# Expert weights of a MoE loaded and multiplied by kind (gates of a pair, then ups) rather than by expert

## The chip, the cores and the metric

The kernel runs on one core of a Trainium2 chip. The metric is the device time of one execution in microseconds. A profiled execution gives a span a little shorter than that time; all moments below are microseconds from the start of this span.

## The reference, cut to what matters

One inference step of a decoder trunk of two layers, in float32, for 256 prompt tokens and 64 sample tokens (320 together, D = 1024). Layer 0 mixes with a gated DeltaNet and a short convolution, layer 1 with a dilated attention. Each layer is followed by a hierarchical mixture of experts, and this is where the change lies:

```python
def hier_moe(h, w_rg, b_rg, w_re, b_re, w_gate, w_up, w_down):
    ...
    for gi in range(N_GROUPS):      # 4 groups of 8 experts, d = 1024, f = 256
        hid = jax.nn.silu(jnp.einsum('td,edf->tef', x, w_gate[gi])) * jnp.einsum('td,edf->tef', x, w_up[gi])
        y = y + jnp.einsum('tef,efd->td', hid * gate[:, gi, :, None], w_down[gi])
```

Every token goes to two experts of one group. Each expert has three matrices of 1024 x 256 (gate, up) and 256 x 1024 (down) in float32, 1 MiB each: 96 MiB of expert weights per layer.

## The kernel before

The experts of a layer are taken in 16 pairs (`PAIRS`), k = 0 to 15; two pairs are a quad. For an expert there are 64 slots for tokens (`SLOTS`). Matmuls with `perm` (lines 1761 to 1767, `gather`) bring the tokens of a quad's four experts into `hg`, transposed. For each pair TensorE then does, in this order (`first_pass`):

- `gate_up(k)`, line 1799: the product of the two experts' tokens with their gate and up matrices. The 1024 rows of contraction are eight chunks c. In a chunk there is one matmul for each expert w of the pair, 512 columns wide (256 of gate, 256 of up); expert 0 writes PSUM rows 0 to 63, expert 1 rows 64 to 127, so that the two use different halves of the array's columns. It needs four loads, the gates and ups of both experts.
- half of the gathers of the next quad, then `turn(k)` (line 1806), which transposes the hidden values after ScalarE's silu and VectorE's product, then the other gathers and, after odd pairs, the slots' gates (line 1779).
- `down(k)`, line 1821, with the down matrices; its result goes through ScalarE and VectorE to SBUF.

The first 14 pairs' results (`FAR`) are scattered by POOL into a DRAM tensor `combine` (line 1166). When all have arrived, POOL loads the prompt's rows of it (line 1174), adds the two copies (1178), TensorE transposes the sums (`fold`, lines 1838 and 1841), and POOL does the same for the sample tokens (lines 1182, 1185), after `fold(0)`. `fold(0)` stands on TensorE ahead of `down(15)`, `fold(2)` after it. `fold_rows[0]` lies in `hg`.

The weights come through SP's DMA queue in program order. There are six buffers of 2 MiB ("twins", `NX`), of two loads each: some in the tensor `ring`, some in `arena`. Pair k uses three of them, j = 0, 1, 2; they are those that pair k - 2 had. `wait_slot` holds the queue until the buffer's former user is done:

```python
            k, j = USER[(n - unit_of[f"moe{l}"]) // 2]
            sp.wait_ge(moe["gate_up" if j < 2 else "down"], PAIRS * l + k + 1)
```

`expert_parts(k)` says what lies in the twins: gate and up of the pair's first expert in twin 0, gate and up of the second in twin 1, both downs in twin 2. A second routine (`expert_pass`) serves experts with more than 64 tokens; it runs only if a flag is set, and no row of it is in this trace.

Of the kernel before, what the change touches and what calls it, by code (L numbers as in the profile page):

```python
# [25 lines left out]
P = 128  # L26
D = 1024
C = D // P
# [13 lines left out]
NG, NE, DE = 4, 8, 256  # L42
HD = 64
SLOTS = 64
# [7 lines left out]
PAIRS, QUADS = NG * NE // 2, NG * NE // 4  # L52
# [50 lines left out]
def trunk_program(nc, I, O):  # L103
# [11 lines left out]
    with ExitStack() as ctx:  # L115
        def sb(name, shape, dt=F32):
            return ctx.enter_context(nc.sbuf_tensor(name, shape, dt))

        def sem(name):
            return ctx.enter_context(nc.semaphore(name))  # L120
# [40 lines left out]
        perm = sb("perm", [P, 2, 3, QS], F32R)  # L161
# [115 lines left out]
        hg = arena[:, HG_AT:HG_AT + 2 * C * QS].rearrange("p (u c s) -> p u c s", u=2, c=C)  # L277
# [4 lines left out]
        sg, hid, hidT = [moe_small[:, DE * i:DE * i + DE] for i in range(3)]  # L282
# [15 lines left out]
        bank = [banks[:, 512 * i:512 * i + 512] for i in range(NBANK)]  # L298
# [368 lines left out]
        def full(eng, k):  # L667

            eng.wait_ge(bank_full[bank_at[k]], turn_at[k])
# [24 lines left out]
        def twin(s):  # L694

            return ring[:, s:s + 2, :] if s < R else \
                arena[:, EXTRA_AT[(s - R) // 2]:EXTRA_AT[(s - R) // 2] + 2 * U].rearrange("p (w n) -> p w n", w=2)
# [7 lines left out]
        for n in range(nunit):  # L705
            for l in range(2):
                if unit_of[f"moe{l}"] <= n < unit_of[f"moe{l}"] + 96:
                    p = n - unit_of[f"moe{l}"]
# [12 lines left out]
        def twin_at(k, j):  # L721

            return 3 * k + j
# [15 lines left out]
        def out_tile(l, m):  # L739

            return tile_of["oh1" if l else "oh", m]
# [97 lines left out]
        def after(eng, who, name):  # L839

            s, order = ORDER[who]
            eng.wait_ge(s, order[name] + 1)
# [30 lines left out]
        def claim(pe, k):  # L873

            for x in (k, k + 1) if k in wide_tiles else (k,):
# [2 lines left out]
                        after(pe, who, name)  # L878


        PASS = ("perm", "gathered", "even", "odd", "slot_gate", "gate_taken", "gate_up", "silu", "hid", "turned", "hidT",
                "down", "y_hi", "y_lo", "turned_perm", "permT", "spread", "tmp", "added", "squared", "paired", "summed", "scaled", "y_turned")
        moe = {k: sem(f"moe_{k}") for k in PASS}
        more = [{k: sem(f"more{l}_{k}") for k in PASS + ("next",) + tuple(f"twin{i}" for i in range(NX))} for l in range(2)]

# [21 lines left out]
        def wait_slot(sp, n):  # L907

            l = 1 if n >= unit_of["moe1"] else 0
            if slot_of[n] >= R and n >= unit_of["moe0"] and (before[n] is None or before[n] < unit_of["moe1"] <= n) \  # L910
                    and (l == 0 or slot_of[n] // 2 != 4):
                if l == 0:
                    after(sp, "dve", ("s", 1))
                    if slot_of[n] // 2 == NX - 1:
                        full(sp, out_tile(0, C - 1))
                else:
                    after(sp, "dve", ("sout", NB - 1))
                    after(sp, "act", ("aout", NB - 1))
            n = before[n]
            if n is None:  # L920
                return
            for l, name in enumerate(("in", "qkv")):
                if 0 <= n - unit_of[name] < SPLIT_UNITS[l]:
                    after(sp, "dve", ("lo", l, 2 * (n - unit_of[name]) + 1))
                    return
            if n in unit_tile:
                full(sp, unit_tile[n])
                return
            l = 0 if n < unit_of["qkv"] else 1
            k, j = USER[(n - unit_of[f"moe{l}"]) // 2]  # L930
            sp.wait_ge(moe["gate_up" if j < 2 else "down"], PAIRS * l + k + 1)

        gate_v = I["w_exp_gate"].rearrange("l g e (p c) f -> (l g e) p (c f)", p=P)
        up_v = I["w_exp_up"].rearrange("l g e (p c) f -> (l g e) p (c f)", p=P)
        down_v = I["w_exp_down"].rearrange("l g e (p f) d -> (l g e) p (f d)", p=P)
# [10 lines left out]

        def expert_parts(k):

            return [(gate_v, 2 * k), (up_v, 2 * k), (gate_v, 2 * k + 1), (up_v, 2 * k + 1), (down_v, 2 * k), (down_v, 2 * k + 1)]

        def expert_twin(l, k, j):

            n = unit_of[f"moe{l}"] + 2 * twin_at(k, j)
            return twin(slot_of[n]), [(unit_loaded[slot_of[n + w]], 16 * load_no[n + w]) for w in range(2)]

        def spare_twin(l, k, j):

            return twin(slot_of[unit_of[f"moe{l}"] + 2 * ((3 * k + j) % NX)])

        def spare_loaded(S, i, k, j):  # L960

            return S[f"twin{(3 * k + j) % NX}"], 32 * (3 * PAIRS // NX) * i + 32 * ((3 * k + j) // NX + 1)
# [17 lines left out]
        GU_BANKS = (0, 1)  # L980
# [8 lines left out]
        def gathered_next(k):  # L989

            return k // 2 + 1, 2 * (k % 2)
# [32 lines left out]
        def _(sp):  # L1024
            def load(n, src, width=256):
                wait_slot(sp, n)
                sp.dma_start(slot(n, width), src).then_inc(unit_loaded[slot_of[n]], 16)

            def load_experts(l, first, end):
                base = unit_of[f"moe{l}"]  # L1030
                for x in range(first, end):
                    k, j = USER[x]
                    for w, (view, e) in enumerate(expert_parts(k)[2 * j:2 * j + 2]):
                        n = base + 2 * x + w
                        wait_slot(sp, n)
                        sp.dma_start(place_of(n), view[NG * NE * l + e])\
                          .then_inc(unit_loaded[slot_of[n]], 16)
# [240 lines left out]
        def _(pe):  # L1278
# [473 lines left out]
            def first_pass(l):  # L1752
# [31 lines left out]
                def gate_up(k):  # L1784
                    q, h = divmod(k, 2)
                    if k >= 2:
                        pe.wait_ge(moe["hidT"], PAIRS * l + k - 1)
                    weights = []
                    for w in range(2):
                        x, loaded = expert_twin(l, k, w)  # L1790
                        for s, n in loaded:
                            pe.wait_ge(s, n)
                        weights.append(x.rearrange("p w (c f) -> p c w f", c=C))
                    for c in range(C):
                        if h == 0:
                            pe.wait_ge(moe["odd" if c // 2 % 2 else "even"], 2 * QUADS * l + 2 * q + c // 4 + 1)
                        for w in range(2):
                            s0 = P * h + SLOTS * w
                            ins = pe.matmul(bank[GU_BANKS[h]][SLOTS * w:SLOTS * w + SLOTS, :].rearrange("p (w f) -> p w f", w=2),  # L1799
                                            hg[:, q % 2, c, s0:s0 + SLOTS], weights[w][:, c], start=(c == 0), stop=(c == C - 1))  # L1800
                    ins.then_inc(moe["gate_up"], 1)

                def turn(k):
                    pe.wait_ge(moe["hid"], PAIRS * l + k + 1)
# [56 lines left out]
                for k in range(PAIRS):  # L1861
                    gate_up(k)
                    q, j = gathered_next(k)
# [52 lines left out]
            def expert_pass(S, l, i):  # L1916
# [36 lines left out]
                def gate_up(q, h):  # L1953
                    k = 2 * q + h
                    pe.wait_ge(S["gate_taken"], QUADS * i + q + 1)
                    weights = []
                    for w in range(2):
                        pe.wait_ge(*spare_loaded(S, i, k, w))
                        weights.append(spare_twin(l, k, w).rearrange("p w (c f) -> p c w f", c=C))
                    for c in range(C):  # L1960
                        if h == 0:
                            pe.wait_ge(S["odd" if c // 2 % 2 else "even"], 2 * QUADS * i + 2 * q + c // 4 + 1)
                        for w in range(2):
                            s0 = P * h + SLOTS * w
                            ins = pe.matmul(bank[0][SLOTS * w:SLOTS * w + SLOTS, :].rearrange("p (w f) -> p w f", w=2),
                                            hg[:, q % 2, c, s0:s0 + SLOTS], weights[w][:, c], start=(c == 0), stop=(c == C - 1))
                    ins.then_inc(S["gate_up"], 1)

                def turn(k):
# [40 lines left out]
                for q in range(QUADS):  # L2010
                    for h in range(2):
                        k = 2 * q + h
# [1176 lines left out]
```

## Time and profile before

| what | value |
|---|---|
| median of 3 executions | 1146.91 us (1144.91 to 1150.45) |
| the profiled execution: time, span | 1151.72 us, 1149.9 us |
| TensorE busy, of the span | 91% |
| TensorE's granted clock, mean | 0.959 of full speed |
| TensorE's weight loads busy (beside matmuls) | 59% |
| VectorE, ScalarE, POOL busy | 35%, 26%, 10% |
| moved in all | 332.15 MB, mean 289 GB/s |
| expert products of layer 0 | 348.85 to about 589.5 us |
| expert products of layer 1 | 881.03 to about 1122.0 us |

A matmul of float32 appears as two instructions, so counts in the trace are twice the program's. The busy share of TensorE counts overlapping matmuls once and is not a share of its peak. The granted clock 1.0 is 2.4 GHz and 0.5 is 1.2 GHz.

### The profile page before, as it was taken

What the parts mean: (1) busy time and instruction counts of PE and PEld (TensorE: products, weight loads), DVE (VectorE), ACT (ScalarE), POOL (GpSimd) and SP (SyncE); (2) the same over time, 40 slices, a digit from 0 to 9 for tenths busy, and PEclk for the clock granted to TensorE, in tenths of its full rate; (3) what the DMA queues carried; (4) which work ended last, traced back from release to release, by engine and by line L of the source; (5) the groups of instructions that cost most, each with busy time, mean ns of one, the idle gap of its engine ahead of it and who ended that gap; (6) DMA issues with size and microseconds to landing.
All of it is one profiled execution on the core that took longest, in us unless ns stands there. A gap on an engine that the chain in (4) does not pass through costs nothing. (4 is left out here: it accounts for less than half of the span.)

```text
span 1149.9 us, 16144 instructions
## 1 busy us (share of the span) xinstructions
PE 1049.1 (91%) x6620; PEld 673.8 (59%) x6620; DVE 406.6 (35%) x948; ACT 295.8 (26%) x584; POOL 119.8 (10%) x164
## 2 busy tenths in 40 slices
PE   6899999997999999988967999889999999888975
PEld 3699778774765444434436999555666444444424
DVE  3575453761262211111135333565235211111115
ACT  2574111230141111101115443555122111101104
POOL 1402000431010000000122002000010000000030
PEclk9899999998989999999978999999998999999997
DMA  9985222768965999999993444899840999999961
GB/s 320 334 296 167 74 74 74 248 236 292 338 256 237 421 420 421 420 422 420 410 328 97 147 147 152 306 351 354 326 176 21 422 420 421 421 420 420 421 275 50
DMA packets 101548, 332.15 MB, mean 289 GB/s; under 512 B 8622, under 2 KB 43502, under 8 KB 74838
## 3 DMA queue, kind: packets, MB, share of 16 engines
q1 hardware_dynamic: 91076, 304.87, 69.1%
q0 software_dynamic: 9424, 23.14, 6.0%
q10 hardware_dynamic: 962, 2.98, 0.8%
q8 instruction: 57, 0.93, 0.3%
q14 instruction: 29, 0.24, 0.1%
HBM read 319.86 MB, written 26.42 MB: 301 GB/s over the span
## 5 line engine op out<-in xcount | busy, mean ns | idle before, releaser
L1799 PE MATMUL bank<-arena 128*64 128x512 f32 x768 | 229.2, 601 | 16.7 <-DMA arena<-in_w_exp_up_dram 8.4
L1799 PEld LDWEIGHTS bank<-arena 128*64 128x64 f32 x768 | 74.2, 138 | 125.0 <-issue 124.9
L2091 ACT ACTIVATE arena<-bank 128x512 f32<-128x512 f32 (+6 forms) x161 | 79.8, 526 | 191.5 <-PE bank L1767 48.0
L1821 PE MATMUL bank<-ring,scratch 128*64 128x512 f32 x512 | 123.1, 625 | 1.3 <-issue 1.3
L1799 PE MATMUL bank<-ring,arena 128*64 128x512 f32 x256 | 114.5, 601 | 6.2 <-DMA arena<-in_w_exp_up_dram 6.2
L2479 DVE SCALAR_TENSOR_TENSOR scratch<-scratch,gslot,bank 128x256 f32<-128x256 f32 x32 | 21.7, 677 | 236.1 <-ACT scratch L2341 236.1
L1291 PE MATMUL bank<-hTh,wh 128*128 128x320 f32 x304 | 96.3, 317 | 7.4 <-DVE hTl L2530 6.5
L1327 PE MATMUL bank<-hT,ring 128*128 128x320 f32 x352 | 98.0, 435 | 0.6 <-issue 0.6
L1293 PE MATMUL bank<-hTh,wl 128*128 128x320 f32 x304 | 95.3, 314 | 0.0
L1292 PE MATMUL bank<-hTl,wh 128*128 128x320 f32 x304 | 95.3, 314 | 0.0
L1327 PEld LDWEIGHTS bank<-hT,ring 128*128 128x128 f32 x352 | 65.9, 190 | 27.5 <-issue 1.3
L1761 PE MATMUL bank<-perm,htokh 128*128 128x256 f32 x256 | 74.6, 312 | 1.5 <-DVE mod L2476 1.0
L1821 PEld LDWEIGHTS bank<-ring,scratch 128*64 128x64 f32 x512 | 35.8, 143 | 63.7 <-issue 61.5
L2341 ACT ACTIVATE scratch<-bank 128x256 f32<-128x256 f32 x32 | 12.3, 384 | 231.7 <-PE bank L1799 231.7
L1761 PE MATMUL bank<-perm,htokl 128*128 128x256 f32 x256 | 68.9, 290 | 0.0
L1761 PEld LDWEIGHTS bank<-perm,htokh 128*128 128x128 f32 x256 | 50.8, 198 | 26.1 <-issue 22.7
L1291 PEld LDWEIGHTS bank<-hTh,wh 128*128 128x128 f32 x304 | 58.3, 192 | 8.3 <-DVE hTl L2530 6.8
L1799 PEld LDWEIGHTS bank<-ring,arena 128*64 128x64 f32 x256 | 34.7, 138 | 42.9 <-issue 42.9
L1292 PEld LDWEIGHTS bank<-hTl,wh 128*128 128x128 f32 x304 | 58.4, 192 | 0.1
L1293 PEld LDWEIGHTS bank<-hTh,wl 128*128 128x128 f32 x304 | 58.3, 192 | 0.0
L1166 POOL DMA_INDIRECT combine<-farA,rows_of x20 | 19.6, 978 | 335.2 <-DVE farA L3021 280.0
L1761 PEld LDWEIGHTS bank<-perm,htokl 128*128 128x128 f32 x256 | 51.0, 199 | 0.0
(355 smaller groups left out, 1478.6 us busy)
## 6 DMA issues: line engine op xcount, KB each, us to landing
ring<-in_w_exp_down_dram SPq DMA_DIRECT2D x64, 1024.0 KB, 18.2
arena<-in_w_exp_gate_dram SPq DMA_DIRECT2D x48, 1024.0 KB, 16.2
arena<-in_w_exp_up_dram SPq DMA_DIRECT2D x48, 1024.0 KB, 18.4
ring<-in_w_ada_dram SPq DMA_DIRECT2D x44, 1024.0 KB, 8.8
ring<-in_w_exp_gate_dram SPq DMA_DIRECT2D x16, 1024.0 KB, 16.7
ring<-in_w_exp_up_dram SPq DMA_DIRECT2D x16, 1024.0 KB, 18.5
ring<-in_w_in_even_dram SPq DMA_DIRECT2D x14, 1024.0 KB, 9.4
ring<-in_w_qkv_odd_dram SPq DMA_DIRECT2D x8, 1024.0 KB, 13.6
```

What stands on the lines that cost most here:

```text
L1166: pool.indirect_dma_start(combine[l].ap(), bass.IndirectOffsetOnAxis(rows_of[:, k:k + 1], 0), far_rows(k), None, bounds_check=2 * T - 1, o ...
L1291: pe.matmul(out, a[0], b[0], start=start, stop=False)
L1292: pe.matmul(out, a[0], b[1], start=False, stop=False)
L1293: return pe.matmul(out, a[1], b[0], start=False, stop=stop)
L1327: ins = pe.matmul(B(k)[:, 0:T], w, rhs(c), start=(c == 0), stop=(c == C - 1))
L1761: pe.matmul(out, x[:, t, P * c:P * c + P], perm[:, q % 2, t, :], start=(t == 0 and x is htokh), stop=False)
L1799: ins = pe.matmul(bank[GU_BANKS[h]][SLOTS * w:SLOTS * w + SLOTS, :].rearrange("p (w f) -> p w f", w=2), hg[:, q % 2, c, s0:s0 + SLOTS], we ...
L1821: ins = pe.matmul(bank[2 + d][rows, :], hidT[:, P * f + SLOTS * w:P * f + SLOTS * w + SLOTS], x[:, w, D * f + 512 * d:D * f + 512 * d + 51 ...
L2091: return act.activation(dst, src, ACT.Copy)
L2341: act.activation(sg, bank[GU_BANKS[k % 2]][:, 0:256], ACT.Silu).then_inc(moe["silu"], 1)
L2479: return dve.scalar_tensor_tensor(out, a, s, b, op0, op1, **kw)
```

## The change

The twins' content is changed: twin 0 holds the gates of both experts, twin 1 the ups of both. `gate_up(k)` becomes two runs: it waits for the gates and multiplies by them over all eight chunks, signals a new semaphore `moe_gate`, then waits for the ups and multiplies by them. Each matmul is 256 columns wide, and there are 32 of them where there were 16. `wait_slot` now releases twin 0 at `moe_gate`, twin 1 at `moe_gate_up`, twin 2 at `moe_down`. ScalarE and VectorE still wait for `moe_gate_up`.

```diff
-            sp.wait_ge(moe["gate_up" if j < 2 else "down"], PAIRS * l + k + 1)
+            sp.wait_ge(moe[("gate", "gate_up", "down")[j]], PAIRS * l + k + 1)
...
-            return [(gate_v, 2 * k), (up_v, 2 * k), (gate_v, 2 * k + 1), (up_v, 2 * k + 1), (down_v, 2 * k), (down_v, 2 * k + 1)]
+            return [(view, 2 * k + w) for view in (gate_v, up_v, down_v) for w in range(2)]
...
                     if k >= 2:
                         pe.wait_ge(moe["hidT"], PAIRS * l + k - 1)
-                    weights = []
-                    for w in range(2):
-                        x, loaded = expert_twin(l, k, w)
+                    for kind, done in enumerate(("gate", "gate_up")):
+                        x, loaded = expert_twin(l, k, kind)
                         for s, n in loaded:
                             pe.wait_ge(s, n)
-                        weights.append(x.rearrange("p w (c f) -> p c w f", c=C))
-                    for c in range(C):
-                        if h == 0:
-                            pe.wait_ge(moe["odd" if c // 2 % 2 else "even"], 2 * QUADS * l + 2 * q + c // 4 + 1)
-                        for w in range(2):
-                            s0 = P * h + SLOTS * w
-                            ins = pe.matmul(bank[GU_BANKS[h]][SLOTS * w:SLOTS * w + SLOTS, :].rearrange("p (w f) -> p w f", w=2),
-                                            hg[:, q % 2, c, s0:s0 + SLOTS], weights[w][:, c], start=(c == 0), stop=(c == C - 1))
-                    ins.then_inc(moe["gate_up"], 1)
+                        for c in range(C):
+                            if h == 0 and kind == 0:
+                                pe.wait_ge(moe["odd" if c // 2 % 2 else "even"], 2 * QUADS * l + 2 * q + c // 4 + 1)
+                            for w in range(2):
+                                s0 = P * h + SLOTS * w
+                                ins = pe.matmul(bank[GU_BANKS[h]][SLOTS * w:SLOTS * w + SLOTS, DE * kind:DE * kind + DE],
+                                                hg[:, q % 2, c, s0:s0 + SLOTS], x[:, w, DE * c:DE * c + DE],
+                                                start=(c == 0), stop=(c == C - 1), skip_group_check=(kind > 0))
+                        ins.then_inc(moe[done], 1)
```

The rest of the diff makes the same change in `expert_pass`.

On SP's queue, at the first loads of layer 0 that wait for a buffer of an earlier pair (pairs 2 and 3; each row is a load with what it waits for), there stood before:

```order
L1036 DMA arena<-in_w_exp_gate_dram 128x2048 [waits moe_gate_up]
L1036 DMA arena<-in_w_exp_up_dram 128x2048 [waits moe_gate_up]
L1036 DMA arena<-in_w_exp_gate_dram 128x2048 [waits moe_gate_up]
L1036 DMA arena<-in_w_exp_up_dram 128x2048 [waits moe_gate_up]
L1036 DMA ring<-in_w_exp_down_dram 128x2048 [waits moe_down] x2
L1036 DMA ring<-in_w_exp_gate_dram 128x2048 [waits moe_gate_up]
L1036 DMA ring<-in_w_exp_up_dram 128x2048 [waits moe_gate_up]
L1036 DMA arena<-in_w_exp_gate_dram 128x2048 [waits moe_gate_up]
L1036 DMA arena<-in_w_exp_up_dram 128x2048 [waits moe_gate_up]
L1036 DMA ring<-in_w_exp_down_dram 128x2048 [waits moe_down] x2
```

and now there stand:

```order
L1036 DMA arena<-in_w_exp_gate_dram 128x2048 [waits moe_gate] x2
L1036 DMA arena<-in_w_exp_up_dram 128x2048 [waits moe_gate_up] x2
L1036 DMA ring<-in_w_exp_down_dram 128x2048 [waits moe_down] x2
L1036 DMA ring<-in_w_exp_gate_dram 128x2048 [waits moe_gate] x2
L1036 DMA arena<-in_w_exp_up_dram 128x2048 [waits moe_gate_up] x2
L1036 DMA ring<-in_w_exp_down_dram 128x2048 [waits moe_down] x2
```

The same bytes in the same buffers; the order of kinds in a pair is gate, gate, up, up, and the first two wait for `moe_gate`.

On TensorE at the end of layer 0 (the product `gate_up(15)`, the transposes `turn(15)`, `fold(0)`, `down(15)` at line 1821, `fold(1)`, `fold(2)`) there stood before, one line for each matmul of `gate_up(15)`, of which the last two are shown:

```order
L1799 MATMUL bank<-ring,arena 64x512
L1799 MATMUL bank<-arena 64x512
L1806 MATMUL bank<-const,scratch 128x128 x2
L1838 MATMUL bank<-const,arena 128x128 x8
L1821 MATMUL bank<-ring,scratch 64x512 x8
L1838 MATMUL bank<-const,farA 128x128 x8
L1841 MATMUL bank<-const,arena 128x64 x8
```

and now, with its products at line 1797:

```order
L1797 MATMUL bank<-ring,arena 64x256 x16
L1797 MATMUL bank<-arena 64x256 x16
L1805 MATMUL bank<-const,scratch 128x128 x2
L1837 MATMUL bank<-const,arena 128x128 x8
L1820 MATMUL bank<-ring,scratch 64x512 x8
L1837 MATMUL bank<-const,farA 128x128 x8
L1840 MATMUL bank<-const,arena 128x64 x8
```

Only the product itself changes, into 16 matmuls with the gates and 16 with the ups; what stands around it keeps its order.

## Rows read from the trace of the kernel before

**Rows 1.** The profile's page: moved GB/s in 40 slices; one row of issues

```profile
GB/s 320 334 296 167 74 74 74 248 236 292 338 256 237 421 420 421 420 422 420 410 328 97 147 147 152 306 351 354 326 176 21 422 420 421 421 420 420 421 275 50
ring<-in_w_exp_down_dram SPq DMA_DIRECT2D x64, 1024.0 KB, 18.2
```

**Rows 2.** Windows: length, busy PE, PEld, DVE, ACT, POOL (count), PEclk, DMA share, GB/s

```profile
352.00:354.00 2.00, 2.00 (x12) 0.62 (x10) 0.00 (x0) 0.00 (x0) 0.00 (x0) 1.00 0.00 0
880.00:886.00 6.00, 6.00 (x49) 2.75 (x50) 1.92 (x6) 0.76 (x1) 0.00 (x0) 1.00 0.00 0
888.00:890.00 2.00, 2.00 (x18) 1.94 (x17) 0.68 (x1) 0.84 (x2) 0.00 (x0) 1.00 0.60 98
1050.00:1080.00 30.00, 26.97 (x161) 13.11 (x160) 5.22 (x11) 3.32 (x7) 1.92 (x2) 1.00 1.01 419
```

**Rows 3.** First product of layers 0 and 1: start, us, engine, line, tile

```profile
348.85 7.09 PE L1799 MATMUL bank<-arena 128*64 128x512 f32 x32
881.03 7.09 PE L1799 MATMUL bank<-arena 128*64 128x512 f32 x32
```

**Rows 4.** Timeline of SP's issues in layer 1: start, us, line, tile and source

```profile
888.16 0.33 SPq L1036 DMA_DIRECT2D arena<-in_w_exp_gate_dram  x1
894.56 0.80 SPq L1036 DMA_DIRECT2D ring<-in_w_exp_down_dram  x2
915.77 0.33 SPq L1036 DMA_DIRECT2D arena<-in_w_exp_gate_dram  x1
...
1034.01 0.33 SPq L1036 DMA_DIRECT2D arena<-in_w_exp_gate_dram  x1
...
1065.08 0.33 SPq L1036 DMA_DIRECT2D arena<-in_w_exp_gate_dram  x1
...
1091.21 0.80 SPq L1036 DMA_DIRECT2D ring<-in_w_exp_down_dram  x2
```

**Rows 5.** TensorE's waits, layer 1: total us, times, longest us

```profile
PE bank L1799 <- DMA ring<-in_w_exp_up_dram: 8.3, 5, 2.0
PE bank L1799 <- DMA arena<-in_w_exp_up_dram: 3.8, 4, 1.1
```

**Rows 6.** Timeline of TensorE, then of POOL, at the end of layer 1

```profile
1104.43 0.61 PE L1799 MATMUL bank<-arena 128*64 128x512 f32 x1 [0.50 <-DMA ring<-in_w_exp_up_dram]
1115.75 1.30 PE L1838 MATMUL bank<-const,arena 128*128 128x128 f32 x8 [2.62 <-POOL arena L1178]
1116.98 5.08 PE L1821 MATMUL bank<-ring,scratch 128*64 128x512 f32 x16
...
1101.41 1.14 POOL L1174 DMA_DIRECT2D arena<-combine  x2 [7.68 <-issue]
1113.36 2.33 POOL L1178 TENSOR_TENSOR arena<-arena 128x1024 f32<-128x1024 f32 x1 [9.76 <-DMA arena<-combine]
```

**Rows 7.** Timeline of TensorE, then of POOL, at the end of layer 0

```profile
598.34 1.11 PE L1841 MATMUL bank<-const,arena 64*128 64x64 f32 x8 [7.75 <-POOL arena L1185]
...
571.35 0.58 POOL L1174 DMA_DIRECT2D arena<-combine  x1 [7.43 <-issue]
580.85 2.34 POOL L1178 TENSOR_TENSOR arena<-arena 128x1024 f32<-128x1024 f32 x1 [7.14 <-DMA arena<-combine]
```

**Rows 8.** Timeline: two steps of the product, then two gather matmuls

```profile
451.45 0.59 PE L1799 MATMUL bank<-ring,arena 128*64 128x512 f32 x1
451.88 0.59 PE L1799 MATMUL bank<-ring,arena 128*64 128x512 f32 x1
451.88 0.14 PEld L1799 LDWEIGHTS bank<-ring,arena 128*64 128x64 f32 x1 [0.26 <-issue]
451.92 0.14 PEld L1799 LDWEIGHTS bank<-arena 128*64 128x64 f32 x1
...
1081.12 0.28 PE L1761 MATMUL bank<-perm,htokh 128*128 128x256 f32 x1
1081.24 0.28 PE L1761 MATMUL bank<-perm,htokl 128*128 128x256 f32 x1
```

More of the change, by code:

```diff
@@ L878, in claim @@
                         after(pe, who, name)
-        PASS = ("perm", "gathered", "even", "odd", "slot_gate", "gate_taken", "gate_up", "silu", "hid", "turned", "hidT",
+        PASS = ("perm", "gathered", "even", "odd", "slot_gate", "gate_taken", "gate", "gate_up", "silu", "hid", "turned", "hidT",
                 "down", "y_hi", "y_lo", "turned_perm", "permT", "spread", "tmp", "added", "squared", "paired", "summed", "scaled", "y_turned")
@@ L1955, in gate_up @@
                     pe.wait_ge(S["gate_taken"], QUADS * i + q + 1)
[L1956 to L1966, printed above, removed]
+                    for kind in range(2):
+                        x = spare_twin(l, k, kind)
+                        pe.wait_ge(*spare_loaded(S, i, k, kind))
+                        for c in range(C):
+                            if h == 0 and kind == 0:
+                                pe.wait_ge(S["odd" if c // 2 % 2 else "even"], 2 * QUADS * i + 2 * q + c // 4 + 1)
+                            for w in range(2):
+                                s0 = P * h + SLOTS * w
+                                ins = pe.matmul(bank[0][SLOTS * w:SLOTS * w + SLOTS, DE * kind:DE * kind + DE],
+                                                hg[:, q % 2, c, s0:s0 + SLOTS], x[:, w, DE * c:DE * c + DE],
+                                                start=(c == 0), stop=(c == C - 1), skip_group_check=(kind > 0))
                     ins.then_inc(S["gate_up"], 1)
```

## The prediction, made before the change was run

> **What bounds the kernel now.** I read the page's 40 slices first. The GB/s row stands at 420 to 422 in slices 14 to 19 and 32 to 38 and reaches no higher anywhere [rows 1]: in both expert stages the weight stream runs at its ceiling, with a DMA share of 1.01 [rows 2]. The same windows show what comes before: 0 GB/s at 352 to 354 and at 880 to 886, with TensorE busy for all of it. All six buffers are full, and the first product is still reading. The product takes 7.09 us in both layers (348.85 and 881.03) [rows 3], and SP issues the first new loads at 888.16, 0.04 us after its end [rows 4]; the stream shows 98 GB/s in the window that follows [rows 2], so it starts some 1.4 us after the issue (98 / 421 of 2 us = 0.5 us at full rate).
>
> From there SP's issues give the cadence. While TensorE sets the pace, two pairs take 915.77 - 888.16 = 27.6 us, 13.8 for one; later 1065.08 - 1034.01 = 31.1, 15.5 for one [rows 4]. Six loads of 1024 KB are 6.29 MB, at 421 GB/s 14.9 us; the scattered results make up the rest. So TensorE could do a pair 1.7 us faster than the stream brings it, and it waits for the ups nine times in layer 1, 12.1 us in all [rows 5]. An expert stage therefore lasts from **when the stream starts** to its last byte, and then **as long as the work lags behind the bytes**. Two moments decide, and TensorE's 91% busy share decides neither.
>
> The end of a stage is a second chain. POOL loads the scattered results at 1101.41, their sum begins at 1113.36, `fold(0)` follows it at 1115.75 after 2.62 us of waiting, and behind it in TensorE's queue stands `down(15)`, 1116.98, 5.08 us long [rows 6]. In layer 0 the same loads take from 571.35 to 580.85, and at the very end TensorE waits 7.75 us for the third sum, 598.34 [rows 7]. Those loads can't start before the results of pair 13 are out, so this chain too begins with TensorE's progress behind the stream.
>
> **The change part by part.**
>
> *Twin 0 is given back at half time.* The gates' product is the first half of 7.09 us, 3.55, so the first loads are issued about 3.5 us earlier in each layer. Does the stream then run through? Layer 1: gates (2 loads, 5.0 us) issued at 884.7, flowing 886.1 to 891.1; the ups' loads issued at 888.3, in time, to 896.1; the downs can't be issued before `down(0)` ends, 894.56 now [rows 4], 894.8 then, so their bytes flow from 896.2. A gap of 0.1 to 0.5 us, where today 4 loads are in the queue and there is none. In pair 1 the gates are freed at about 898.2, the ups at 901.8, both ahead of the queue's end at 901.2 to 906.2, and after that the stream falls behind TensorE by over 1 us a pair and can't run dry. Gain: 3.5 - 0.1 (the slower product, below) - 0.4 = **3.0 us per layer**, bounds 2.0 and 3.5.
>
> *The product no longer waits for the last of four loads.* Gates now land a twin's time (5.0 us) before the ups, and TensorE has room: the ups of a pair land every 15.5 us; after them TensorE has 3.5 us of ups' product and 13.8 - 7.1 = 6.7 us of other work, and is free 10.2 us behind, when the next gates are just landing (15.5 - 5.0 = 10.5). Gates take 3.6, so they are done 1.4 us before the next ups. The work thus lags 3.55 us less behind the stream: `down(13)`, the scatter, the fold's loads, `turn(15)` all move up by it. `down` has its weights: they land 5.0 us behind the ups, it starts 3.5 + 3 us behind them. Gain 3.55 - 0.4 (two pairs' extra cost) = **3.2 us per layer**, bounds 1.5 and 3.5 in layer 0. In layer 1 the fold's loads then overlap more of the weight stream, which is either 9.5 us to the sum (as under the full stream of layer 0 [rows 7]) or 12.0 as now [rows 6]. Issued at 1101.4 - 6.2 = 1095.2, the sum begins at 1104.7 to 1107.2 and `fold(0)` is possible 2.4 us later, 1107.1 to 1109.6. `down(15)`'s weights are issued at 1091.21 now [rows 4]; with the 18.2 us that such loads take [rows 1] they land at 1109.4, 3.0 earlier by the first gain, up to 2 us later by the fold loads' bytes: 1106.4 to 1108.4. So `down(15)` starts between 1108.4 and 1110.8 for 1116.98: together 6.2 to 8.6 us; I take 6.4, near the end that needs nothing but the two shifts.
>
> *Sixteen wide matmuls per pair become 32 narrow ones.* The trace has no 256-column float32 product with two experts side by side. Two 512-column matmuls, one per expert, run together every 0.43 us (451.45, 451.88) [rows 8], which is the time of the columns alone; the two loads of 0.14 us each start with them, 0.04 apart, and stand under the stream for 0.18 of 0.43 us. A step of half the width lasts 0.215, and 0.18 still fits. From below: 0 for 16 added steps. From above: the gather matmuls, also 256 columns but single pass, follow each other in 0.12 us where the columns need 256 / 2.4 = 0.107, so 0.013 for each start: 16 x 0.013 = 0.2 us per pair. I take 0.2, since that row has a larger weight load in a shorter matmul. It is hidden in the middle of the stages by the 1.7 us of slack, and it counts in the two terms above. Without that slack it would be 32 x 0.2 = 6.4 us.
>
> *At nothing:* the same bytes and the same buffers; SP's third wait per pair stands in a queue that is otherwise idle; ScalarE's silu still waits for the whole product, as before; the waits for the gathered tokens are passed in the first half. The second routine does not run. What the stages give is passed on: between them TensorE and VectorE work without the stream, whose first layer-1 loads are shifted with the buffers.
>
> Sum: layer 0 gives 3.0 + 3.2 = 6.2, layer 1 6.4, together 12.6 us. The profiled execution of 1151.7 would become 1139.1. It lies 4.8 us above the median of the runs, so for the median I take 1146.9 - 12.4 = **1134.5 us**.
>
> **The rivals.**
>
> *Weight loads come out from under the narrow matmuls, slower.* If the next pair of loads can't run beside the running matmuls, each of the 16 added steps costs its 0.18 us [rows 8]: 2.9 us per pair, 13.8 + 2.9 = 16.7. That is above the 15.5 of the stream. TensorE then sets the whole stage: 16 pairs of 16.7 = 267 us for the 241 of today (348.85 to 589.5 in layer 0), +26 per layer, some 1199 us in all. It decides from 1.7 us per pair, 0.106 per added step. The rows speak against it: today's steps are 0.43 us apart, with the loads inside. The Trainium skill, "TensorE: Matmul & The Clock Gate", section "The mechanism", says that a weight load overlaps running matmuls only when its row group differs; here all matmuls use all rows, and by that rule the exposed case would hold. The trace contradicts it for the wide form, since then 0.43 would not be reached. Chance 0.09.
>
> *Only the start is gained.* The lag may come back at the end: the three fold loads share the stream with weights (and in layer 0 with the next layer's), and if their landing is set by the bytes ahead of them, not by their issue, the second gain is lost. For it speaks the 12.0 us they took in layer 1. Then 2 x 3.0 = 6.0: 1141 us. Chance 0.12.
>
> *Only the lag is gained.* If the stream runs dry in the first pairs, since each release now brings 2 loads and not 4, the start's 3.0 is lost in gaps: 2 x 3.2, 1140.5 us. Against it stands the computed gap of at most 0.5. Chance 0.06.
>
> *No change.* Shorter waits but more of them may leave TensorE at 1.2 GHz more often: `down(15)` took 5.08 us where sixteen such instructions need 3.4 at full clock, after a wait of 2.62. Eight more such drops on the path would undo the gain; or both ends are held by the bytes. Around 1145. Chance 0.08.
>
> **How the numbers follow.** The forecast as described has 0.65. Its own range is 1130.5 to 1138: below, 14.2 + 2.2 us (nothing lost, the fold loads quick); above, 2 x (2.0 + 1.5) + 2. The range that reaches to the one-sided cases is **1129 to 1143**. A change of 0.5%, 5.7 us, is what such a measurement can tell. Faster than 1141.2: 0.65, half of the start's case, most of the lag's and a part for gains that I have not seen, 0.78. Within: 0.12. Slower: 0.10.
>
> **What would show it.** The profile after should have SP's first waiting issue of layer 1 some 3.5 us after the product's start, not 7.1, and no window under 300 GB/s from 4 us on. The product's steps should be 0.21 to 0.23 us apart. TensorE should wait for the ups for about 1 to 1.5 us in the middle of a product. From the last ups' arrival to the start of `turn(15)` there should be about 4.7 us, not 8.3. The first fold load should be issued 6 us earlier in both layers, counted from the first product. Steps of 0.3 us and more, or a stage without waits for weights, would make the first rival true; a fold sum that begins no earlier, the second.

## The result, and the profile after

The changed kernel takes 1143.59 us (median of 20 executions, 1139.03 to 1147.82) against 1148.72 us for the kernel before (20 executions). The ratio is 0.9958, with a 95% interval of 0.9944 to 0.9972: about 4.8 us faster (the medians differ by 5.1). A second comparison of the same two kernels (below) gave 0.9940, 0.9922 to 0.9959, about 6.9 us. The forecast was 12.4 us. About 40 to 55% of it came.

The first half of the mechanism is there. The page's GB/s row again stands at its ceiling of 418 to 421 in both stages, in slices 14 to 20 and 33 to 38:

```profile
GB/s 319 336 284 185 74 74 75 214 269 283 350 256 234 420 420 420 420 421 421 418 318 135 148 148 123 316 342 354 319 222 50 409 420 421 420 421 420 419 279 54
```

The first product of layer 1 and SP's first waiting issues of that layer, from the timelines of TensorE and SP:

```profile
876.95 7.13 PE L1797 MATMUL bank<-arena 128*64 128x256 f32 x64
...
880.66 0.81 SPq L1036 DMA_DIRECT2D arena<-in_w_exp_gate_dram  x2
884.12 0.85 SPq L1036 DMA_DIRECT2D arena<-in_w_exp_up_dram  x2
890.52 1.34 SPq L1036 DMA_DIRECT2D ring<-in_w_exp_down_dram  x2
```

Twice as many instructions take 7.13 us where the wide ones took 7.09 [rows 3]. The gates' loads are issued 3.71 us after the product's start, where it was 7.13 (888.16 - 881.03) [rows 3, 4]. The windows that follow (length, busy time of PE, PEld, DVE, ACT, POOL, then PEclk, DMA share, GB/s) show the stream running at full rate within 2.4 us of the issue; compare [rows 2]. Narrower windows show the first traffic in 881.6 to 881.8, 4.7 us after the product's start; in the kernel before it is in 889.1 to 889.3, 8.1 us after. So the stream starts 3.4 us earlier as well:

```profile
881.00:883.00 2.00, 2.00 (x22) 1.32 (x20) 0.00 (x0) 0.00 (x0) 0.00 (x0) 1.00 0.56 131
883.00:885.00 2.00, 2.00 (x18) 1.43 (x15) 0.46 (x1) 0.38 (x1) 0.00 (x0) 1.00 1.02 430
```

TensorE's waits in layer 1 have changed their shape, but they are still there (total us, times, longest us; compare [rows 5]):

```profile
PE bank L1797 <- DMA ring<-in_w_exp_up_dram: 5.9, 3, 3.4
PE bank L1840 <- POOL arena L1185: 5.2, 1, 5.2
PE bank L1797 <- DMA arena<-in_w_exp_up_dram: 1.6, 2, 0.9
PE bank L1797 <- DMA arena<-in_w_exp_gate_dram: 1.6, 3, 0.5
```

Two of them are long and have no counterpart of that length in layer 1 before: 3.4 us for ups, and 5.2 us for POOL's third sum. Both are at the end of the stage, TensorE's timeline first, then POOL's (compare [rows 6]):

```profile
1079.27 7.08 PE L1797 MATMUL bank<-arena 128*64 128x256 f32 x64
1092.78 3.67 PE L1797 MATMUL bank<-arena 128*64 128x256 f32 x32 [0.54 <-DMA arena<-in_w_exp_gate_dram]
1099.83 5.36 PE L1797 MATMUL bank<-ring,arena 128*64 128x256 f32 x32 [3.37 <-DMA ring<-in_w_exp_up_dram]
1106.63 1.04 PE L1837 MATMUL bank<-const,arena 128*128 128x128 f32 x8
1108.71 3.65 PE L1820 MATMUL bank<-ring,scratch 128*64 128x512 f32 x16 [1.05 <-issue]
1118.64 1.11 PE L1840 MATMUL bank<-const,arena 64*128 64x64 f32 x8 [5.25 <-POOL arena L1185]
...
1089.54 1.14 POOL L1174 DMA_DIRECT2D arena<-combine  x2 [7.54 <-issue]
1101.47 2.34 POOL L1178 TENSOR_TENSOR arena<-arena 128x1024 f32<-128x1024 f32 x1 [9.74 <-DMA arena<-combine]
1109.16 2.34 POOL L1178 TENSOR_TENSOR farA<-farA 128x1024 f32<-128x1024 f32 x1 [5.35 <-DMA farA<-combine]
1111.45 1.08 POOL L1182 DMA_DIRECT2D arena<-combine  x2
```

Counted from the first product of the layer, POOL's fold loads are issued at 212.6 us; it was 220.4 (1101.41 - 881.03) [rows 3, 6]. They are 7.8 us early, as hoped. But the last ups' product starts at 222.9, and it was 223.4 (1104.43): only 0.5 us of the stream's 3.4 us have reached it. In layer 0 the same product starts at 225.4 (575.54 - 350.16), after a wait of 3.8 us, where the whole product had started at 225.1 (573.93 - 348.85) without a wait. The chain that ended last now names what comes between:

```profile
1091.18 17.91 DMA farA<-combine
1109.09 0.07 issue
1109.16 2.34 POOL farA L1178
```

The second pair of fold loads needs 17.9 us. They and the last weights are in the stream at the same time. The very end is not at full rate: the mean busy share of the DMA engines falls to 0.11, 0.06 and 0.04 while a small remainder is still on its way, and in the kernel before as well (0.09, 0.06 and 0.02 in the three windows from 1113 to 1116). `down(15)` at 1108.71 and the second sum at 1109.16 both start just after the last traffic (windows of the changed kernel, in the same order as above):

```profile
1106.00:1107.00 1.00, 0.65 (x6) 0.65 (x7) 0.30 (x1) 0.17 (x1) 0.00 (x0) 1.00 0.11 45
1107.00:1108.00 1.00, 0.67 (x7) 0.43 (x4) 0.30 (x2) 0.21 (x1) 0.00 (x0) 1.00 0.06 25
1108.00:1109.00 1.00, 0.29 (x2) 0.23 (x4) 1.00 (x5) 0.00 (x0) 0.00 (x0) 1.00 0.04 16
```

### The profile page after: what moved, and what is told of

Same layout as the page of the kernel before. It is cut to its first block and busy times, and to the rows that moved or that the text cites. A ratio compares the mean times of both kernels' runs of the same rounds, so it can differ in the third digit from the quotient of the medians.

```text
span 1142.7 us, 18192 instructions
## 1 busy us (share of the span) xinstructions
PE 1043.2 (91%) x7644; PEld 748.5 (66%) x7644; DVE 406.9 (36%) x948; ACT 296.0 (26%) x584; POOL 119.9 (10%) x164
## 5 line engine op out<-in xcount | busy, mean ns | idle before, releaser
L1797 PE MATMUL bank<-arena 128*64 128x256 f32 x1536 | 174.2, 382 | 11.9 <-DMA arena<-in_w_exp_up_dram 10.4
L1797 PEld LDWEIGHTS bank<-arena 128*64 128x64 f32 x1536 | 114.5, 138 | 76.0 <-issue 29.8
L1820 PE MATMUL bank<-ring,scratch 128*64 128x512 f32 x512 | 116.9, 598 | 2.3 <-issue 1.7
L2478 DVE SCALAR_TENSOR_TENSOR scratch<-scratch,gslot,bank 128x256 f32<-128x256 f32 x32 | 21.7, 677 | 235.6 <-ACT scratch L2340 235.6
L1797 PE MATMUL bank<-ring,arena 128*64 128x256 f32 x512 | 60.0, 388 | 8.9 <-DMA ring<-in_w_exp_up_dram 5.9
L1797 PEld LDWEIGHTS bank<-ring,arena 128*64 128x64 f32 x512 | 40.3, 140 | 30.6 <-issue 16.0
L1166 POOL DMA_INDIRECT combine<-farA,rows_of x20 | 19.6, 979 | 321.0 <-DVE farA L3020 269.5
L2545 DVE TENSOR_TENSOR wl<-ring,wh 128x1024 fp32r<-128x1024 f32 x30 | 36.8, 1230 | 37.1 <-ACT wh L2090 37.0
```

Source lines behind the costliest of these rows:

```text
L1166: pool.indirect_dma_start(combine[l].ap(), bass.IndirectOffsetOnAxis(rows_of[:, k:k + 1], 0), far_rows(k), None, bounds_check=2 * T - 1, o ...
L1820: ins = pe.matmul(bank[2 + d][rows, :], hidT[:, P * f + SLOTS * w:P * f + SLOTS * w + SLOTS], x[:, w, D * f + 512 * d:D * f + 512 * d + 51 ...
L2478: return dve.scalar_tensor_tensor(out, a, s, b, op0, op1, **kw)
L2545: result("dve", ("lo", l, n), dve.tensor_tensor(wl[:, n % NH, :], place_of(unit)[:, U // 2 * (n % 2):U // 2 * (n % 2) + U // 2], wh[:, n % ...
```

## The experiments

All are compared with the kernel before on the same chip, by ratio of medians. In the table the **stage** of a layer is the time from its first product to the start of `fold(2)`, read from TensorE's timeline of each profiled execution (kernel before, layer 1: 1126.68 - 881.03 = 245.65); **last ups** is the start of the last ups' product (of the whole product where all four loads are needed) from the first product of layer 1, with TensorE's idle time in front of it. Times and ratios come from many executions; the three columns of the trace come from one execution each, and the two profiles of the changed kernel alone differ by 1.1 us in the last ups.

| kernel | us | ratio (95%) | stage 0 | stage 1 | last ups, wait |
|---|---|---|---|---|---|
| before (first comparison) | 1148.72 | 1 | 249.5 | 245.65 | 223.4, 0.5 |
| changed | 1143.59 | 0.9958 (0.9944 to 0.9972) | 246.0 | 241.7 | 222.9, 3.4 |
| changed, again | 1142.61 | 0.9940 (0.9922 to 0.9959) | 245.95 | 241.9 | 221.8, 1.65 |
| split only | 1148.76 | 0.9999 (0.9985 to 1.0014) | 249.0 | 244.4 | 225.5, 3.4 |
| release only | 1145.52 | 0.9973 (0.9958 to 0.9988) | 247.2 | 243.6 | 221.4, 0.4 |
| before, no fold loads | 1144.74 | 0.9955 (0.9937 to 0.9973) | 249.4 | 241.15 | 223.4, 2.15 |
| changed, no fold loads | 1132.01 | 0.9851 (0.9828 to 0.9874) | 242.05 | 235.6 | 220.9, 0.3 |
| before, third loads early | 1148.73 | 1.001 (0.9989 to 1.003) | 248.2 | 243.6 | 223.9, 2.5 |
| changed, third loads early | 1139.12 | 0.9922 (0.9893 to 0.9951) | 245.6 | 242.0 | 222.1, 1.7 |
| the same, again | 1138.58 | 0.9899 (0.9872 to 0.9927) | 246.7 | 240.2 | 223.0, 3.3 |
| changed, fold loads held | 1146.35 | 0.999 (0.9971 to 1.001) | 249.25 | 243.2 | 220.4, 0.3 |
| held, third loads early | 1146.72 | 0.9996 (0.9974 to 1.0018) | 248.5 | 243.7 | 221.2, 0.3 |
| held, third early, down first | 1143.59 | 0.9937 (0.9908 to 0.9967) | 247.05 | 241.9 | 220.55, 1.25 |

**One half of the change at a time.** Split only gives the gates' buffers back as late as before:

```diff
-            sp.wait_ge(moe[("gate", "gate_up", "down")[j]], PAIRS * l + k + 1)
+            sp.wait_ge(moe[("gate_up", "gate_up", "down")[j]], PAIRS * l + k + 1)
```

> The changed kernel, but twin 0 (gates) is given back only when the whole product is done, as before. Theory 1 (bytes): at the end of a stage POOL's fold loads, issued earlier now, take their bytes from the weight stream, so that the last ups and downs land later and the shorter lag is mostly lost; then this kernel is 0 to 2 us faster than before, its last ups land at the same distance from the stage's start as before or later, and TensorE waits 3 us or more for them. Theory 2 (the lag counts in full, the start's gain is what was lost): 5 to 6.5 us faster than before.

It measured no difference: 0.9999, anything from 1.6 us slower to 1.7 us faster. So the shorter lag alone is worth at most 1.7 us. SP issues its first waiting loads as late as before (7.17 us after the product's start), its fold loads are issued at 215.3 us (1093.22 - 877.95), 5.1 us earlier than before, and its last ups arrive 2.1 us *later* than in the kernel before:

```profile
1093.22 1.14 POOL L1174 DMA_DIRECT2D arena<-combine  x2 [7.53 <-issue]
1105.09 2.34 POOL L1178 TENSOR_TENSOR arena<-arena 128x1024 f32<-128x1024 f32 x1 [9.68 <-DMA arena<-combine]
...
1103.50 5.36 PE L1797 MATMUL bank<-ring,arena 128*64 128x256 f32 x32 [3.36 <-DMA ring<-in_w_exp_up_dram]
```

Release only waits for all four loads ahead of the gates' product:

```diff
+                        if kind == 0:
+                            for s, n in expert_twin(l, k, 1)[1] + loaded:
+                                pe.wait_ge(s, n)
```

(in place of the wait for `loaded` in each of the two runs)

> The changed kernel, but TensorE waits for all four loads ahead of the gates' product, as before; the gates' buffers are still given back at half time. Theory 1 (bytes): the stage's end is set by when the stream started, so nearly all that the change brings is here: 3.5 to 5.5 us faster than before, and TensorE's lag behind the last ups is 7 us again. Theory 2 (the lag counts, the start is lost): 0 to 1.5 us faster than before.

3.1 us faster (1.4 to 4.8), a little under what was expected for the bytes, and about half of what the change brings (4.8 and 6.9 us). Its stages are 2.3 and 2.1 us shorter than before. The two halves together make 3.2 us, which agrees with the whole only within the intervals; the release is the half that can be told from zero.

**The contention taken away.** Both kernels without POOL's fold loads of the prompt rows, the sums made of what lies in the buffers (the prompt's far results are then not the reference's; 2 MB less are moved per layer):

```diff
-                for t in range(2):
-                    for x in range(2):
-                        pool.dma_start(fold_rows[t][:, x, :], ...).then_inc(fold_loaded[t], 16)
                 for t in range(2):
-                    pool.wait_ge(fold_loaded[t], 32 * (l + 1))
-                    pool.tensor_tensor(fold_rows[t][:, 0, :], fold_rows[t][:, 0, :], fold_rows[t][:, 1, :], ALU.add)\
+                    pool.tensor_tensor(fold_rows[t][:, 0, :], fold_rows[t][:, 0, :], fold_rows[t][:, 0, :], ALU.add)\
```

> The kernel before without POOL's two pairs of fold loads for the prompt rows (2 MB a layer); their sums add what lies in the buffers. So the prompt rows of the fold are not those of the reference. Both theories: 5 to 9 us faster than before, since down(15) and the third loads wait less. It is the base for the next kernel.

> The changed kernel without POOL's fold loads for the prompt rows, as in the kernel before it. Theory 1 (bytes): with the contention taken away both gains of the change count, start and lag: 10 to 13 us faster than the kernel before without these loads, TensorE does not wait over 1.5 us for the last ups, and the last ups land about 5 us earlier from the stage's start than in the changed kernel. Theory 2 (something else ate half of the gain, such as gaps or clock drops): 4 to 6 us faster than the kernel before without these loads, as with them.

This pair of runs decides. The kernel before gains 3.9 us by the omission (less than the 5 to 9 expected), the changed kernel 10.6 and 11.6 from its own two medians. Between the two lie 1144.74 - 1132.01 = 12.7 us, where with the fold loads there are 5.1 and 7.1; the 5 executions of the one (1129.70 to 1134.56) and the 12 of the other (1139.03 to 1147.58) do not overlap. Without these fold loads the change is worth what was forecast. The omission takes away two things at once, though: 2 MB from the stream, and the sums' waits in POOL's and TensorE's queues. The last ups of the changed kernel without fold loads, against those of the kernel before without them:

```profile
1092.73 3.67 PE L1792 MATMUL bank<-ring,arena 128*64 128x256 f32 x32 [0.34 <-DMA ring<-in_w_exp_up_dram]
```

```profile
1102.18 0.61 PE L1794 MATMUL bank<-arena 128*64 128x512 f32 x1 [2.15 <-DMA ring<-in_w_exp_up_dram]
```

The first is 220.9 us from its layer's start (871.82), the second 223.4 (878.80): 2.5 of the stream's 3.4 us. In the changed kernel with fold loads the ups came at 222.9 and, in its second profile, at 221.8: the fold loads cost them 2.0 and 0.9 us, not the 5 expected, and 2.7 us in layer 0 (225.4 for 569.97 - 347.30 = 222.7). In the kernel before they cost them nothing, 223.4 with and without.

What the bytes do is clearest at the end of layer 1's stage, in the moment of the last traffic before POOL's third loads (from narrow windows of each trace, counted from the layer's first product; the weights' queue and POOL's together):

| kernel | last traffic | `down(15)` starts |
|---|---|---|
| before | 234.3 | 235.95 |
| split only | 234.4 | 234.4 |
| release only | 232.3 | 233.8 |
| changed | 231.7 | 231.8 |
| before, no fold loads | 229.3 | 232.9 |
| changed, no fold loads | 226.8 | 227.3 |

Two things move this moment. The earlier release moves it by 2.0 to 2.6 us. The fold loads move it by 5.0 and 4.9 us in the two kernels, which is their 2 MB at 421 GB/s (2.1 / 0.421 = 5.0). The split moves it by nothing. With fold loads the changed kernel starts `down(15)` as soon as the stream is empty, so a shorter lag has nothing left to give there. Without them the kernel before starts it 3.6 us after the stream's end, and the changed kernel only 0.5 us after: this is where the lag's gain can be seen. Each value is from one execution, and layer 0, whose weights are followed by the next loads, has no such end.

**Who shall have the stream.** First the third fold loads (sample rows) ahead of POOL's second sum:

```diff
                 for t in range(2):
                     pool.wait_ge(fold_loaded[t], 32 * (l + 1))
                     pool.tensor_tensor(...).then_inc(fold_summed, 1)
-                pool.wait_ge(folded, 3 * l + 1)
-                for x in range(2):
-                    pool.dma_start(fold_rows[0][0:NS, x, :], ...).then_inc(fold_loaded[2], 16)
+                    if t == 0:
+                        pool.wait_ge(folded, 3 * l + 1)
+                        for x in range(2):
+                            pool.dma_start(fold_rows[0][0:NS, x, :], ...).then_inc(fold_loaded[2], 16)
```

> The kernel before, but POOL issues the third fold loads (sample rows) as soon as fold(0) is done, ahead of its second sum and of its wait for the second fold loads. Theory 1 (bytes): in the kernel before both fold loads land within 2.4 us of each other and the third loads are held up by the second sum alone, about 1 us a layer, and in layer 1 VectorE holds fold(2) anyway: 0 to 1.5 us faster than before. Theory 2 (the third loads hold the end by themselves in both kernels): 3 us or more faster.

> The changed kernel with the same edit. Theory 1 (bytes): here the second fold loads land 18 us after their issue, between weights, and hold POOL and with it the third loads after fold(0) is long done in layer 1 (1107.7 to 1111.5); moving the third loads ahead gives back 3 us in layer 1 and 1 us in layer 0: 7.5 to 9.5 us faster than before. Theory 2: as much faster than the changed kernel as the one above is than before.

> The changed kernel with the third fold loads ahead of the second sum, once more. If its gain over the changed kernel is real it is 2 to 4 us faster than that again. In its first trace down(15), at half clock and late, took the place of the third loads as what holds fold(2), so that the stage was no shorter; if that is the rule, it is within 1.5 us of the changed kernel.

> The changed kernel once more, unaltered, beside the next two: 3 to 6.5 us faster than before.

In the kernel before it brings nothing. In the changed one it measures 0.9922, where the unaltered changed kernel was not run beside it, and 0.9899, beside 0.9940 for the changed kernel. That is the fastest version whose result is the reference's: 4.0 us under the changed kernel in the same comparison (1138.58 and 1142.61), with intervals that overlap only at their ends. The stages show little of it: both together take 487.6 and 486.9 us in its two profiled executions, 487.7 and 487.9 in the changed kernel's. In the first of them POOL had its third sum done at 1109.75, and `fold(2)` came at 1114.56, held by VectorE behind a `down(15)` that took 6.42 us:

```profile
1103.54 6.42 PE L1821 MATMUL bank<-ring,scratch 128*64 128x512 f32 x16 [1.63 <-issue]
1114.56 0.68 PE L1841 MATMUL bank<-const,arena 64*128 64x64 f32 x8 [3.58 <-DVE xT L2479]
...
1107.41 2.34 POOL L1186 TENSOR_TENSOR arena<-arena 64x1024 f32<-64x1024 f32 x1
```

A part lies behind the stage. From the start of layer 1's `fold(2)` to the end of the span the changed kernel takes 24.06 and 26.22 us, at a mean granted clock of 0.64 and 0.60; with the third loads early it takes 23.04 and 23.00 us, at 0.75. The two executions of the second comparison:

```profile
1113.78:1140.00 26.22, 17.29 (x88) 15.67 (x88) 11.89 (x35) 9.63 (x21) 0.00 (x0) 0.60 0.16 53
1116.80:1139.80 23.00, 12.84 (x88) 11.73 (x88) 11.85 (x35) 9.47 (x21) 0.00 (x0) 0.75 0.18 60
```

That makes 1.0 to 3.2 us; where the rest comes from is not shown.

Then the other way round, the weights first: POOL issues its fold loads only when the last gates' product is done.

```diff
+                pool.wait_ge(moe["gate"], PAIRS * (l + 1))
```

> The changed kernel, but POOL issues its first fold loads only when the last pair's gates' product is done. Theory 1 (bytes): the last ups and downs land about 5 us earlier, TensorE's wait for the last ups shrinks from 3.4 to under 1 us, but the fold loads then come behind the weights; the stage's bytes end at the same moment and the time is within 2 us of the changed kernel's: 3 to 7 us faster than before. Theory 2 (the fold loads alone hold the end, whatever the weights do): 3 us or more slower than the changed kernel.

> Both edits on the changed kernel. Theory 1 (bytes): as the kernel with the third loads early, within 2 us: 6 to 10 us faster than before. Theory 2: 3 us or more slower than that.

In both runs the time of theory 1 missed. The last ups arrive early, though by 0.6 to 2.5 us and not 5, TensorE waits 0.33 us for them, and yet the kernel loses nearly all of the change's gain: 0.999 and 0.9996. That is the size that theory 2 gave; the second is 7.6 us slower than the kernel with the third loads early in the same comparison. (The unaltered changed kernel was not run in it.) The bytes may end at the same moment, but the work behind them doesn't:

```profile
1104.39 0.44 PE L1806 MATMUL bank<-const,scratch 128*128 128x128 f32 x2 [1.17 <-DVE scratch L2479]
1110.87 1.97 PE L1838 MATMUL bank<-const,arena 128*128 128x128 f32 x8 [6.04 <-POOL arena L1179]
1112.77 4.92 PE L1821 MATMUL bank<-ring,scratch 128*64 128x512 f32 x16
...
1099.81 1.14 POOL L1175 DMA_DIRECT2D arena<-combine  x2 [14.29 <-PE bank L1798]
1108.48 2.33 POOL L1179 TENSOR_TENSOR arena<-arena 128x1024 f32<-128x1024 f32 x1 [6.48 <-DMA arena<-combine]
```

`fold(0)` stands on TensorE ahead of `down(15)`. It waits 6.04 us for POOL, and `down(15)`, whose weights had come (last traffic of their queue 226.8 us after the layer's first product, 1105.9), stands behind it. The last run puts `down(15)` first:

```diff
-                    if k == PAIRS - 1:
-                        fold(0)
                     down(k)
+                    if k == PAIRS - 1:
+                        fold(0)
```

(and on VectorE the add of `fold(0)` behind the result of `down(15)`)

> The changed kernel with the fold loads held until the last gates' product, the third loads early, and down(15) ahead of fold(0) on TensorE (and on VectorE). Holding alone left TensorE idle for 6 us in front of fold(0), with down(15) and its landed weights behind it. Theory 1 (the weights' bytes come first, and what follows them is used): the idle time is filled, fold(2) comes 2 to 4 us earlier than with the hold alone, and the kernel is as fast as the changed one or up to 2 us faster. Theory 2 (the fold loads alone hold the end): as with the hold, 3 us slower than the changed kernel.

0.9937, as fast as the changed kernel (0.9940 beside it); the stages are 1.4 and 1.8 us shorter than with the hold and the early third loads, 2.2 and 1.25 shorter than with the hold alone, at the lower end of the 2 to 4 expected. The wait in front of `fold(0)` is gone:

```profile
1103.86 5.35 PE L1822 MATMUL bank<-ring,scratch 128*64 128x512 f32 x16 [1.94 <-DMA ring<-in_w_exp_down_dram]
1109.14 1.09 PE L1839 MATMUL bank<-const,arena 128*128 128x128 f32 x8
```

So the order on TensorE gives back what the hold had lost against the changed kernel. It does not show that the hold is free: this kernel also has the third loads early, and with those and no hold the kernel took 1138.58 us in the same comparison, 5.0 us less (6 executions of 1135.56 to 1141.56 against 7 of 1139.20 to 1147.72). `down(15)` first without the hold was not tried. A third buffer, that would let all six fold loads go out at once, was not tried.

## Why the prediction was wrong, step by step

*What bounds the stages* held: the stream's start, its bytes, and the work behind them. What it left out is that the fold loads belong to the bytes.

*Twin 0 given back at half time* held in kind and nearly in size. First issue 3.71 us after the product's start (forecast 3.5), no window of 2 us under 300 GB/s between the stream's start and its end in layer 1, ups landing earlier from the layer's start. The first traffic came 1.0 us after the issue, not 1.4. The term was 3.0 us per layer; release only measures 3.1 us for both layers together (1.4 to 4.8), its stages 2.3 and 2.1, and without fold loads the last ups come 2.5 us earlier. So 2.1 to 2.5 us per stage in the traces. The product itself costs 0.04 us more.

*The product no longer waits for the last of four loads* is the step that failed, at 3.2 us per layer and 3.4 in the sum for layer 1. It was true up to POOL's issue: the fold loads were issued 7.8 us earlier. What followed was taken from the length of such loads ("9.5 us to the sum or 12.0"), and their bytes were allowed to delay `down(15)`'s weights by up to 2 us. They delay the last ups too, on which the step itself rests, and in layer 1 the fold loads' bytes move the end of the whole stream by 5 us. The second pair of fold loads landed after 17.9 us, which was in neither bound; the third loads stand behind it in POOL's queue. In the sum, `down(15)` was to start 6.2 to 8.6 us earlier and started 4.2 us earlier (1108.71 - 876.95 = 231.8, for 235.95), and `fold(2)`, that ends the stage, 4.0. In layer 0, where the sum had 6.2 us and no loss by the fold loads, they were issued 9.8 us earlier (562.86 - 350.16 = 212.7, for 222.5) and took 12.5 us to their first sum where it had been 9.5; the stage became 3.45 us shorter. Split only puts the step's worth at 1.7 us at most for the whole kernel, where 6.6 had been counted.

*Sixteen wide matmuls become 32 narrow ones* was put at 0.2 us per pair, from above. It is 0.04 (7.13 for 7.09), at the lower end. The first rival (weight loads come out from under the matmuls) is refuted: 32 steps of two loads and two matmuls take 7.13 us. The Trainium skill, "TensorE: Matmul & The Clock Gate", section "The mechanism", has the rule that was weighed there, that a weight load overlaps running matmuls only when its row group differs. The measurement differs from it in both forms: all these matmuls use all 128 rows, and the loads cost nothing that can be seen.

*The rivals.* "Only the start is gained" comes nearest to what happened, with the cause that was written beside it, that the fold loads' landing is set by the bytes ahead of them. It had a chance of 0.12 and 6.0 us; 4.8 were measured, 6.9 in the second comparison. It is not the whole: the changed kernel's stages are 1.2 to 1.9 us shorter than release only's. The sentence that spoke for it, 12.0 us for these loads in layer 1, had the answer: in the kernel before they were already sharing the stream with the last weights. Issuing them earlier moves them further in among the weights and leaves the stream's end where it was (234.3 and 234.4 for before and split only). "Only the lag is gained" is refuted by the two halves. "No change" named clock drops. They are seen: the last ups' product took 5.36 us after waits of 3.33 to 3.37 us in three kernels (changed, split only, third loads early again), and 3.67 after the waits of 1.65 and 1.68 in two others. In the changed kernel that is 1.7 us behind the late ups in layer 1, and it did not occur in layer 1 of its second profile, where `down(15)` took 6.58 us instead.

*Whether contention explains all of it:* the pair without fold loads gives 12.7 us between its two kernels, the size of the forecast, and their stages differ by 7.4 and 5.55 us, 12.9 together. So the fold loads cause the loss. In layer 1 the stream's end shows that their bytes do; how the loss in time divides between late ups, late downs, the third loads behind the second sum and the lower clock was not separated. Of the profiled executions the stages became 3.5 and 4.0 us shorter, 7.4 together, more than the 4.8 to 5.1 of the medians; the profiled execution of the kernel before took 1151.72 us, longer than 19 of the 20 that its median is taken from.

## What to carry to other kernels

When a stream at its ceiling ends a stage, a shorter lag behind it is worth only what is left after all transfers of the end are put on one account of bytes: whatever is issued earlier by the change, in any queue, is taken from the stream. Starting the stream earlier counted for 2.1 to 2.5 of its 3.4 us here, and giving back half of a buffer at half of its use is a cheap way to it. Before the sum is made, list the small transfers of the last 20 us and ask which of them the change moves in among the large ones, and what stands behind each in its engine's queue.

## What the runs showed of the hardware

A step of two 64-column weight loads (0.14 us each, on different column halves) and two concurrent matmuls of 256 float32 columns takes 7.13 / 32 = 0.22 us, the loads costing nothing that can be seen; 0.43 for 512 columns, so narrow steps cost nothing here down to this width.

Loads from POOL's queue and from SP's were in the stream at the same time. Four POOL loads of 512 KB took 11.9 us to the first sum and 19.6 to the second (1089.54 to 1101.47 and 1109.16) under weights; issued behind most of the weights in the held kernel, 8.7 us to the first (1099.81 to 1108.48). When 2 MB of them were left out, the last traffic of layer 1's stage came 5.0 and 4.9 us earlier.

TensorE's granted clock fell between its two levels after the wait of 3.37 us for the last ups: 1.00 (2.4 GHz) in 1095 to 1100, a mean of 0.66 in 1100 to 1105, and 0.50 (1.2 GHz) in the windows of 1 us from 1101 to 1104 within it:

```profile
1095.00:1100.00 5.00, 1.63 (x16) 1.03 (x14) 0.00 (x0) 0.00 (x0) 0.00 (x0) 1.00 0.97 399
1100.00:1105.00 5.00, 5.00 (x32) 3.49 (x29) 0.00 (x0) 0.00 (x0) 2.34 (x1) 0.66 0.72 294
```
